# Differential attention: the gate chunk of a step ahead of the turning of the probabilities, the branch chunk behind it

**Profile.** The page is one execution under the profiler, slowest core; times in us unless marked ns, Lnnn a source line. Parts: engine busy times, 40 slices in busy tenths (PEclk is TensorE's granted clock), DMA queues, the critical chain, the costliest instruction groups (busy, mean ns, idle before and its releaser), DMA issues.

```text
span 2440.6 us, 38264 instructions
## 1 busy us (share of the span) xinstructions
PE 2369.0 (97%) x16021; PEld 2136.5 (88%) x16021; DVE 1237.3 (51%) x2245; ACT 872.8 (36%) x1638; POOL 728.8 (30%) x500
## 2 busy tenths in 40 slices
PE   7999999999999999999999999999999999999998
PEld 5887787788999999999978868887888999999997
DVE  5426247434247762653763361673433577437356
ACT  3334245533224431422243352555332243223231
POOL 0320221101342453453312203210113435435432
PEclk9999999999999999999999999999999999999999
DMA  8413222222331322222271132212232312222211
GB/s 289 144 55 122 65 91 62 71 69 87 108 91 53 104 70 70 87 70 61 79 267 55 51 126 77 95 46 72 85 104 85 98 52 71 87 70 70 85 55 52
DMA packets 234153, 216.46 MB, mean 89 GB/s; under 512 B 8310, under 2 KB 217598, under 8 KB 233726
## 3 DMA queue, kind: packets, MB, share of 16 engines
q1 hardware_dynamic: 225911, 193.77, 25.1%
q10 hardware_dynamic: 8071, 20.25, 2.4%
HBM read 204.92 MB, written 9.08 MB: 88 GB/s over the span
## 4 chain that ended last, share of the span: by engine, by line
PE 88%; DVE 6%; ACT 3%; POOL 2%; issue 1%; DMA 0%; ACTq 0%; DVEq 0%
PE ps L810 57%; PE ps L899 11%; PE ps L953 4%; PE ps L1006 2%; POOL w_lo L758 2%; PE ps L1023 2%; PE ps L985 2%; PE ps L995 2%; PE ps L1246 1%; PE ps L820 1%; ACT w_hi L1421 1%; DVE h_lo L1871 1%; PE ps L974 1%; DVE stat L1963 1%; PE ps L1199 1%
## 5 line engine op out<-in xcount | busy, mean ns | idle before, releaser
L758 POOL TENSOR_TENSOR w_lo<-raw,w_hi 128x512 fp32r<-128x512 f32 x488 | 715.9, 1497 | 1677.4 <-ACT w_hi L1421 1060.3
L810 PE MATMUL ps<-h_hi,w_hi 128*128 128x320 f32 (+2 forms) x2368 | 620.2, 314 | 4.0 <-POOL w_lo L758 4.0
L810 PE MATMUL ps<-h_hi,w_lo 128*128 128x320 f32 (+2 forms) x2368 | 607.5, 309 | 0.0
L810 PE MATMUL ps<-h_lo,w_hi 128*128 128x320 f32 (+2 forms) x2368 | 607.1, 309 | 0.0
L810 PEld LDWEIGHTS ps<-h_hi,w_hi 128*128 128x128 f32 x2368 | 414.4, 188 | 10.5 <-issue 4.1
L810 PEld LDWEIGHTS ps<-h_lo,w_hi 128*128 128x128 f32 x2368 | 414.1, 188 | 0.8
L810 PEld LDWEIGHTS ps<-h_hi,w_lo 128*128 128x128 f32 x2368 | 413.4, 188 | 0.0
L1421 ACT ACTIVATE w_hi<-raw 128x2048 fp32r<-128x2048 f32 (+2 forms) x110 | 203.6, 1851 | 295.7 <-PE ps L810 220.1
L1963 DVE TENSOR_REDUCE stat<-ps 128x1 f32<-128x640 f32 (+3 forms) x160 | 107.9, 674 | 175.1 <-PE ps L995 114.2
L899 PE MATMUL ps<-w_hi,h_hi 128*128 128x512 f32 (+1 forms) x480 | 182.0, 379 | 10.2 <-DVE h_lo L1871 7.1
L899 PE MATMUL ps<-w_hi,h_lo 128*128 128x512 f32 (+1 forms) x480 | 179.1, 373 | 0.0
(11 more groups left out here) (291 smaller groups left out, 3305.5 us busy)
## 6 DMA issues: line engine op xcount, KB each, us to landing
raw<-in_w_mod SPq DMA_DIRECT2D x48, 1024.0 KB, 5.1
raw<-in_w_up SPq DMA_DIRECT2D x88, 512.0 KB, 4.8
raw<-in_w_gate SPq DMA_DIRECT2D x32, 1024.0 KB, 5.4
raw<-in_w_in SPq DMA_DIRECT2D x20, 1024.0 KB, 5.1
raw<-in_w_down SPq DMA_DIRECT2D x16, 1024.0 KB, 4.7
w_br<-in_w_branch ACTq DMA_DIRECT2D x8, 1024.0 KB, 4.9
raw<-in_w_out SPq DMA_DIRECT2D x8, 1024.0 KB, 4.9
raw<-in_w_down SPq DMA_DIRECT2D x8, 768.0 KB, 4.1
```

Source lines behind the costliest of these rows:

```text
L758: ins = nc.gpsimd.tensor_tensor(w_lo[SLOT[s]][:, c0:c1], raw[u % RAW][:, c0:c1], w_hi[SLOT[s]][:, c0:c1].bitcast(F32), ALU.subtract)
L810: ins = mm(out, w_at(w_hl[wi]), at_(x_hl[xi]), start=first and q == 0, stop=final and q == 2)
```

**Starting point.**

| | us |
|---|---|
| median of 3 runs | 2443.16 (2442.8 to 2444.63) |
| the profiled execution, whole | 2442.41 |
| its span | 2440.6 |
| PE busy | 2369.0 (97%) |
| DVE, ACT, POOL busy | 1237.3, 872.8, 728.8 |
| mean granted clock of TensorE | 0.994 of full speed |

**Reference program.**

```
def diff_attention(q, k, v, lam):
    def block(qb):
        s = jnp.einsum('bqhcd,bkhcd->bhcqk', qb, k).astype(jnp.float32) * scale
        p = jax.nn.softmax(s, axis=-1)
        a = p[:, :, 0] - lam * p[:, :, 1]
        return jnp.einsum('bhqk,bkhe->bqhe', a.astype(v.dtype), v)
...
branches = jnp.einsum('blnc,ncd->blnd', jnp.stack([o_ret, o_win, o_diff, o_mla], axis=2), p['w_branch'])
gates = jax.nn.sigmoid((h @ p['w_gate'] + p['b_gate']).reshape(b, l, N_BRANCH, D_MODEL))
mixed = jnp.sum(gates * branches, axis=2) @ p['w_out']
```

**Patch.** In the table of fillers of differential attention, and there alone, each pair of a branch chunk and a gate chunk is swapped. A step that held `[branch(c), gate(c + 2)]` now holds `[gate(c + 2), branch(c)]`. Since the modulation units are put in at fixed positions of the same list, the steps around them come out as follows (numbers of chunks as in the table, without the offset of 16; "row" is the modulation row):

| step | before | after |
|---|---|---|
| 0 | gate 1 | gate 1 |
| 1 | branch 0, gate 2 | gate 2, branch 0 |
| 2 | branch 1, mod | gate 3, mod |
| 3 | row, gate 3 | row, branch 1 |
| 4, 5 | branch 2, gate 4; branch 3, gate 5 | gate 4, branch 2; gate 5, branch 3 |
| 6 | branch 4, mod | gate 6, mod |
| 7 | row, gate 6 | row, branch 4 |
| 8, 9; 12, 13; 16, 17 | branch, gate | gate, branch |
| 10, 14 | branch, mod | gate, mod |
| 11, 15 | row, gate | row, branch |
| 18 to 21 | branch 13; branch 14; gate 15; branch 15 | gate 15; branch 13; branch 14; branch 15 |

`ROUND_AT[2]` goes from [4, 9, 14, 21] to [3, 9, 14, 20] by its own rule. With one filler in a step, that filler stands ahead of the turning.

```diff
     for c in range(14):
-        items += [branch(c), gate(c + 2)]
+        items += [gate(c + 2), branch(c)] if br == 2 else [branch(c), gate(c + 2)]
     items += [branch(14), branch(15)]
...
-        assert steps[18:] == [[branch(13), gate(15)], [branch(14), branch(15)]], steps[18:]
-        steps[18:] = [[branch(13)], [branch(14)], [gate(15)], [branch(15)]]
+        assert steps[18:] == [[gate(15), branch(13)], [branch(14), branch(15)]], steps[18:]
+        steps[18:] = [[gate(15)], [branch(13)], [branch(14)], [branch(15)]]
```

**After the run.** The edit hardly moved the run time (+0.23%).

| | before | after |
|---|---|---|
| median, us (20 runs each, taken together) | 2442.98 (2441.45 to 2444.95) | 2449.24 (2443.41 to 2452.26) |
| profiled execution: span, us | 2440.6 | 2447.0 |
| mean granted clock | 0.994 | 0.993 |

The ratio after to before is 1.0023, 95% interval 1.0017 to 1.0029: slower, by 6.3 us in the medians. The forecast was 2449.0 us. The total is nearly exact, but the sum under it was 0.5 us too high in each layer, and a part of the measured total comes from a place that the sum did not have.

The account below looks back on a forecast made before the run. PE, busy for 97% of the span, was taken to set the time through its instruction list and few waits. Terms of 2.93 us a layer, 5.9 for both, led to a median of 2449.0 us; range 2445.5 to 2452.5 (8 in 10).

Parts of the forecast that it names:

- Short steps: Steps 7, 11, 15: PE's work falls below the chain, so PE waits 0.87 us at the next scores, 2.61 a layer.
- The chain: Scores, DVE's maximum, ACT's exponentials, next scores: with DVE free, two score groups cannot be closer than 4.29 us.
- The neighbours again: Each PE group's neighbours change in the swapped steps; the prediction took nothing for that.
- POOL beside the norm: Step 5: POOL's low part doubles DVE's norm of head 4, so PE waits 1.2 us at step 6's scores.
- Rival 1: POOL starts behind head 4's norm in step 5, the 1.2 us vanish in both layers: 2446.6 us; chance 0.16.
- Rival 3: Second and third low parts meet norms in steps without PV, 0.8 us more four times: 2452.2 us; chance 0.08.
- `take_branch` and the cover of plain steps: Ordinary steps: later `take_branch` lengthens the chain to 5.76 us, still inside 6.60 without PV, so no cost; cover 0.84.
- The tail: Steps 18 to 21: step 19's wait goes (-0.49), the PV wait shrinks (-0.27), the last wait grows (+0.1).
- The +0.1 for ACT's quarters: Last wait of the tail: two rounding quarters replace the tanh between ACT's copies of heads 18 and 19, 0.1 us longer.
- The sum: Differential attention: 2.61 - 0.22 + 1.2 - 0.49 - 0.27 + 0.1 = 2.93 us a layer, 5.9 us for both.
- The clock: One lower-clock stretch in each layer behind the tail, as before, with nothing added to the sum.
- Rival 4: The clock falls twice in each tail: 2451.6 us; chance 0.10.

Follow-up runs that it names:

- Run 3: Changed kernel with the first product of the branch chunk of steps 7, 11 and 15 made twice: 2449.24 us, ratio 1.0023 to before.
- run 4: Changed kernel with the first product of the branch chunk of steps 9, 13 and 17 made twice: 2454.07 us, ratio 1.0035 to before.
- Run 1: Changed kernel with the rounding put back to before's steps, [4, 9, 14, 21]: 2442.83 us beside before's 2443.79, ratio 1.0009.
- run 2: Changed kernel with steps 1, 4, 5, 8, 9, 12, 13, 16 and 17 back to branch, gate: 2445.81 us, ratio 1.0006 to before.
- Run 5: Kernel before with only the pairs of steps 1, 4, 5, 8, 9, 12, 13, 16 and 17 swapped: 2457.55 us, ratio 1.0055.
- run 6: Kernel before with only the changed kernel's last steps (18 to 21): 2438.42 us beside before's 2443.44, ratio 0.9985.
- run 8: The changed kernel once more, unaltered: 2449.61 us, ratio 1.0022 to before.
- run 7: Kernel before up to step 15, then gate chunks earlier and branch chunks behind the last scores: 2435.2 us, ratio 0.9966.
- run 9: Kernel before with the first branch product of steps 4, 8, 9, 12 and 13 made twice: 2446.05 us beside 2443.53, ratio 1.0016.

**Why the prediction was right, and where it wasn't.**

The sign, the size and the range held: 2449.24 against 2449.0 (2445.5 to 2452.5). The mechanisms that it named for the steps were found; that the number came so close is luck. By its steps:

- **Short steps: right mechanism, 0.16 us too much each.** Predicted 0.87 us at steps 8, 12 and 16, measured 0.71, 0.72, 0.71. The chain was exact (4.28 against 4.29); PE's work was 3.57 us (4.28 - 0.71), not 3.42. The turning takes 383.52 - 382.94 = 0.58 in front of a branch chunk, where I had 0.50 in front of a gate chunk, and the branch chunk in front of scores a little more than 1.18. The step that failed reads "the neighbours of each group change, and I take nothing for that". Runs 3 and 4 show the sides: PE work here is free up to the wait, and 0.53 us a product elsewhere.
- **The neighbours again, in the long steps.** Steps with a gate and a branch chunk kept their length (14.48 us for 8 and 9 together, before and after): the turning takes 0.54 instead of 0.46, and the gate chunk 3.63 between scores and turning instead of 3.69 between turning and scores. Steps 6 and 7 together grew by 0.50 us (0.87 - 0.22 - 0.15), steps 10 and 11 and steps 14 and 15 by 0.79 each: 2.08 in place of the 2.61 - 0.22 = 2.39 predicted.
- **POOL beside the norm: right.** Predicted 1.2 us at step 6, with POOL's start 0.9 behind the scores and a norm of 3.28. Measured 1.09, 0.84 and 3.34; step 5 itself grew by 1.17. Run 1 shows it from one side, run 2 that the queue behind `take_branch` is its other condition. What the prediction did not say is that the earlier slot is only part of the price: with POOL back in its old slot the other table still pays 0.72 of the 1.17 us at other steps (run 1). Rival 1, a POOL that misses the norm, was further off than its "some tenths of a microsecond": POOL came 0.28 us ahead of the norm, but one that starts with the norm still covers it, and behind an undisturbed norm's end, 2.76 us after the scores, it would have had to start 1.9 us later. Rival 3 did not come: the second low part stretched one norm, in step 12, which holds a PV (2.5 us from the norm's start to its end, 1.7 undisturbed), the third stretched none, and no wait followed at step 13 or 17. The Trainium skill ("GPSIMD Engine Reference", 1. Specifications) says that GpSimd's SBUF interfaces are shared with VectorE and names VectorE's instructions with two SBUF inputs, or in a 2-port mode, as those that contend. By that rule, the trace agrees: the two instructions of the norm take 1.38 and 1.80 us beside POOL and 0.61 and 0.88 without, while the maxima, which read PSUM, stay at 0.81. The second of the two has two inputs of 640 columns from SBUF; the first has one and two columns of scalars, and no run here shows whether it runs in such a mode.
- **`take_branch` and the cover of plain steps: right.** It starts 0.19 us behind the scores in steps 5 and 9 (0.3 predicted), the maxima 2.76 behind them in step 9 (2.85 predicted), and no wait came in steps 9, 13 or 17. Run 5 shows the cover gone: 0.24 us at steps 11 and 15, and 2.83 at step 7, where POOL is beside the norm too.
- **The tail: right, its gain 0.17 us too small.** Predicted -0.49 - 0.27 + 0.1 = -0.66 in a layer. From step 18's scores to the last PV the measured lengths give -0.26 between step 19's scores and the first of the two PVs and -0.57 in the rest, -0.83 together, and the tail by itself (run 6) -0.84. The +0.1 for ACT's quarters did not come: the last wait is 0.86, as before.
- **The sum.** 2.08 + 1.17 - 0.83 = 2.42 us a layer, with 2.44 measured and 2.93 predicted; 4.9 in place of 5.9.
- **The clock: wrong.** "One stretch in each layer as before is what I take" did not hold: the stretches behind the tails are gone, and two came ahead of the changed code, in the places that run 8 shows again. Rival 4 was wrong for after, whose sparser tail lost no clock at all (1.00 in both windows); the same tail did lose it once in run 2 (0.65 at 460 to 464 us). As to the rule behind it, the Trainium skill ("TensorE: Matmul & The Clock Gate", Part 1: The HAM clock gate) has idle stretches of PE as what costs the clock. The trace agrees in part: two of the four stretches stand behind waits (1.07 us at 253, 2.04 in the tail of layer 2), the other two behind 20 products of two columns, between which PE does not wait; and the same passages at full clock in the other kernel show that it takes more than the passage. The total came out within 0.3 us because a sum of steps that was 1.0 us too high met 1.4 us that the sum did not have.

**What stays open.** What chooses the places of the stretches, and why after runs near 2449 in 18 of 20 runs and at 2443.4 and 2443.5 in two. Run 3's profile, without the stretches at 160 and 252, is 4.8 us shorter in span than after's with the same 128.3 us in the changed part, about the distance of these clusters (0.9 of the 4.8 lie between the last products of layer 1 and the first of layer 2). The granted clocks show that the clusters go with the clock; where the runs without a profile lost it, they don't tell. One row goes with the stretches ahead in all 11 profiles, and it lies long before them. At the start of the kernel the clock is at the lower level for a time, and the four profiles that have the stretches at 162 and 254 us (after, runs 4, 7 and 8) are those in which it is still there at 34.6 to 35.2 us. In the seven others it is back at full speed by then. After, then before:

```profile
34.60:35.20 0.60, 0.60 (x3) 0.47 (x2) 0.00 (x0) 0.00 (x0) 0.00 (x0) 0.50 0.00 0
34.60:35.20 0.60, 0.60 (x6) 0.18 (x9) 0.00 (x0) 0.00 (x0) 0.00 (x0) 1.00 0.00 0
```

This is a coincidence of times in 11 profiles and no cause shown: no run moved the start alone.

**What to carry to other kernels.**

Before moving fillers between steps, write down for each step PE's work and the chain that must fit into it, and add what the neighbouring engine does to that chain in the same microseconds: a POOL instruction beside two VectorE instructions doubled them, and cost 1.2 us in its step, of which its old slot gave back 0.45. Keep the long filler in the step whose chain has grown, and look at the tail apart, since there a change that loses as a whole held a gain (run 6), and a better one lay beside it (run 7). Where the effect sought is under 0.3% of a kernel whose bound is TensorE, compare the changed part in the trace and not the total alone: lower-clock stretches elsewhere are of the same size, and each sparse passage of PE (waits, two-column products) is a place for one.

**What was not expected of the hardware.**

- A part of the kernel with a stretch at the lower clock in it is 1.5 to 2.1 us longer. The stretch comes behind a sparse passage of PE, but the same passage with the same 1.1 us wait brings it in one kernel and not in another, also where the passage runs before anything that the edit touches.
- Time did not add: 5.4 us of plain work on PE raised the median by 2.5 us (run 9), as stretches at the lower clock went with it.
- The length of a group depends on its neighbour: a turning takes 0.46 us ahead of a gate chunk, 0.54 ahead of a branch chunk, and 0.50 and 0.58 where a modulation row precedes it.
